# Splitting the tail of a down-projection three ways, and filling six tiles by halves behind a norm

### What does this kernel compute?

```python
def _rmsnorm(x, g):
    x32 = x.astype(jnp.float32)
    y = x32 * lax.rsqrt(jnp.mean(x32 * x32, axis=-1, keepdims=True) + EPS) * g.astype(jnp.float32)
    return y.astype(x.dtype)

def _layer(x, ...):
    m, ... = _mixer(_rmsnorm(x, norm_mix_pre[l]), ...)      # [xr|q|k|v|g] = h @ w_in, LRU, attention, @ w_out
    x = x + _rmsnorm(m, norm_mix_post[l])
    f, ffn_state = _conv_ffn(_rmsnorm(x, norm_ffn_pre[l]), ffn_prev, w_up[l], ffn_conv_w[l], ffn_conv_b[l], w_down[l])
    x = x + _rmsnorm(f, norm_ffn_post[l])

def _conv_ffn(h, prev, w_up, conv_w, conv_b, w_down):
    u = h @ w_up
    u, conv_state = _causal_dwconv(u, prev, conv_w, conv_b)
    val, gate = jnp.split(u, 2, axis=-1)
    return (jax.nn.gelu(gate, approximate=True) * val) @ w_down, conv_state
```

### What was edited?

Down-projection, passes 1 to 3: chunks 5, 6 and 7 (before: 6 and 7) are computed by halves of 256 positions. The stats of the first half of the norm behind it run inside the second half of chunk 5 (before: 6). In layer 0 the first-half stats of layer 1's input norm run inside the second half of chunk 7, before its matmul k = 24 (before: behind the whole down-projection). ScalarE's order follows, and VectorE makes the first half of `h` before the second half's residual (before: after two of its eight chunks). Behind the norm of the mixer's input (passes 1 to 3) and of the FFN's input, `first_tiles` fills six tiles (before: four).

```diff
     def tiles_of(p, i, oc):
-        return [(0, TP)] if p > 0 and i == "fpost" and oc < 6 else parts_of(p, 0, i)
+        return [(0, TP)] if p > 0 and i == "fpost" and oc < 5 else parts_of(p, 0, i)
...
             for k in range(nk):
-                if k == 8 and between:
-                    between()
+                if between and k == between[0]:
+                    between[1]()
...
             for l in range(DEPTH):
-                norm_stats(p, l, "mpre", 0)
+                if l == 0:
+                    norm_stats(p, l, "mpre", 0)
...
-                    first_tiles(p, l, "mpre", [(("xr", p, l, cc, s), wx, cc * 128, c0, n) for cc in ccs for s, (c0, n) in enumerate(subs)]
-                                + [(("k", p, l, kv, 0), wkv, kv * 128, 0, TP) for kv in kvs])
+                    tiles = [(("xr", p, l, cc, s), wx, cc * 128, c0, n) for cc in ccs for s, (c0, n) in enumerate(subs)]
+                    tiles[2:2] = [(("k", p, l, kv, 0), wkv, kv * 128, 0, TP) for kv in kvs]
+                    first_tiles(p, l, "mpre", tiles)
+                    if 3 in ccs:
+                        filled.reached["blk", p, "win", l, 0] = filled.count
...
                 def without_samples():
-                    first_heads((0, 1), (0, 1))
-                    heads("xr", 0, (2, 3))
+                    first_heads(range(4), (0, 1))
                     heads("q", 2, (0, 1))
                     gates(0)
                     gates(1)
...
-                        first_tiles(p, l, "fpre", [(("u", p, l, cc, s), wv[s], cc * 128, 0, TP) for cc in (0, 1) for s in "vg"])
-                    for cc in range(2 if pb == 0 else 0, 4):
+                        first_tiles(p, l, "fpre", [(("u", p, l, cc, s), wv[s], cc * 128, 0, TP) for cc in (0, 1, 2) for s in "vg"])
+                    for cc in range(3 if pb == 0 else 0, 4):
...
-                for oc in range(6):
+                for oc in range(5):
                     for s in range(len(tiles_of(p, "fpost", oc))):
                         down(oc, s)
-                down(6, 0)
-                down(7, 0)
-                down(6, 1, lambda: norm_stats(p, l, "fpost", 0))
-                down(7, 1)
+                for oc in (5, 6, 7):
+                    down(oc, 0)
+                down(5, 1, (8, lambda: norm_stats(p, l, "fpost", 0)))
+                down(6, 1)
+                down(7, 1, (24, lambda: norm_stats(p, l + 1, "mpre", 0)) if l + 1 < DEPTH else None)
                 norm_stats(p, l, "fpost", 1)
...
-                branch_out(p, l, "fpost", 6, 0)
-                branch_out(p, l, "fpost", 7, 0)
+                for oc in (5, 6, 7):
+                    branch_out(p, l, "fpost", oc, 0)
                 rstd_of(p, l, "fpost", 0)
+                branch_out(p, l, "fpost", 5, 1)
+                if l + 1 < DEPTH:
+                    squares(p, l, "fpost", 0, range(3))
                 branch_out(p, l, "fpost", 6, 1)
                 if l + 1 < DEPTH:
-                    squares(p, l, "fpost", 0, range(4))
+                    squares(p, l, "fpost", 0, range(3, 8))
+                    rstd_of(p, l + 1, "mpre", 0)
                 branch_out(p, l, "fpost", 7, 1)
                 rstd_of(p, l, "fpost", 1)
                 if l + 1 < DEPTH:
-                    squares(p, l, "fpost", 0, range(4, 8))
-                    rstd_of(p, l + 1, "mpre", 0)
...
-            residual(p, l, i, 1, (0, 1))
-            h_of(p, *nxt, 0)
-            residual(p, l, i, 1, range(2, 8))
+            if i == "fpost":
+                h_of(p, *nxt, 0)
+                residual(p, l, i, 1, range(8))
+            else:
+                residual(p, l, i, 1, (0, 1))
+                h_of(p, *nxt, 0)
+                residual(p, l, i, 1, range(2, 8))
             h_of(p, *nxt, 1)
```

### What does the profiler show before the change?

The page is one execution under the profiler, slowest core; times in us unless marked ns, Lnnn a source line. Parts: engine busy times, 40 slices in busy tenths (PEclk is TensorE's granted clock), DMA queues, the critical chain, the costliest instruction groups (busy, mean ns, idle before and its releaser), DMA issues.

```text
span 3166.8 us, 57753 instructions; the slowest of 8 cores (3133.0 to 3166.8 us)
## 1 busy us (share of the span) xinstructions
PE 2800.4 (88%) x16764; PEld 1532.8 (48%) x16990; DVE 2002.7 (63%) x3661; ACT 1818.1 (57%) x3431; POOL 1070.5 (34%) x2076
## 2 busy tenths in 40 slices
PE   5699997699998899989998889989997889988898
PEld 2355564355565354544445354545445454444544
DVE  3736945637935659375855659384865649375691
ACT  3645954536945558364755548354764538454682
POOL 1202631202622128231652217231552117421370
PEclk9899998899998999999999999999999989999998
DMA  7656893666894368937696369936696277844684
GB/s 148 107 77 102 140 153 58 107 88 102 142 167 97 64 115 158 158 67 123 111 173 126 66 109 157 163 62 122 114 170 122 55 133 134 151 80 82 112 154 94
DMA packets 109242, 369.46 MB, mean 117 GB/s; under 512 B 12040, under 2 KB 21832, under 8 KB 108680
## 3 DMA queue, kind: packets, MB, share of 16 engines
q0 software_dynamic: 98400, 332.44, 62.2%
q1 hardware_dynamic: 10536, 33.31, 3.8%
HBM read 685.88 MB, written 20.35 MB: 223 GB/s over the span
## 4 chain that ended last, share of the span: by engine, by line
PE 64%; DVE 10%; issue 10%; ACT 7%; DMA 4%; POOL 3%; DVEq 0%; ACTq 0%; SPq 0%; POOLq 0%
PE ps L437 39%; PE ps L795 6%; PE ps L807 6%; PE ps L464 3%; DMA wslot<-win_r 2%; PE ps L447 2%; DMA wslot<-wup_r 1%; DVE xc L1358 1%; DVE nmax L1404 1%; PE ps L427 1%; DVE mbuf L1304 1%; DVE h L1284 1%; POOL Ug L1850 1%; PE ps L848 1%; POOL wslot L1695 1%
## 5 line engine op out<-in xcount | busy, mean ns | idle before, releaser
L437 PE MATMUL ps<-h,wslot 128*128 128x512 bf16 (+1 forms) x4879 | 1048.9, 373 | 27.3 <-DMA wslot<-wup_r 12.0
L437 PEld LDWEIGHTS ps<-h,wslot 128*128 128x128 bf16 x4992 | 474.5, 99 | 589.0 <-issue 45.9
L437 PE MATMUL ps<-A,wslot 128*128 128x512 bf16 (+2 forms) x2920 | 464.6, 321 | 1.6 <-DVE A L1633 0.4
L1651 DVE SCALAR_TENSOR_TENSOR cvv<-Uv,smalls,cvv 128x512 f32<-128x512 f32 x512 | 381.3, 745 | 39.9 <-ACT cvv L1206 28.7
L1651 DVE SCALAR_TENSOR_TENSOR cvg<-Ug,smalls,cvg 128x512 f32<-128x512 f32 x512 | 381.6, 745 | 19.0 <-ACT cvg L1206 7.9
L437 PEld LDWEIGHTS ps<-A,wslot 128*128 128x128 bf16 x2944 | 289.7, 98 | 175.0 <-issue 5.5
L927 ACT ACTIVATE sq<-ps 128x256 bf16<-128x256 f32 (+2 forms) x220 | 94.5, 430 | 383.4 <-PE ps L437 381.8
L1296 DVE TENSOR_SCALAR mbuf<-ps,smalls 128x256 f32<-128x256 f32 (+1 forms) x92 | 45.6, 496 | 404.5 <-ACT sq L927 404.5
L795 PE MATMUL ps<-h,wslot 128*128 128x512 bf16 (+1 forms) x1242 | 261.1, 351 | 26.3 <-DMA wslot<-win_r 15.0
L1695 POOL DMA_DIRECT2D wslot<-wup_r x256 | 136.2, 548 | 214.6 <-PE ps L437 109.7
L464 PE MATMUL ps<-h,wslot 128*128 128x256 bf16 (+4 forms) x919 | 153.8, 341 | 56.5 <-DVE h L1284 56.5
(11 more groups left out here) (224 smaller groups left out, 4643.6 us busy)
## 6 DMA issues: line engine op xcount, KB each, us to landing
wslot<-wup_r POOLq DMA_DIRECT2D x256, 512.0 KB, 9.8
wslot<-win_r POOLq DMA_DIRECT2D x144, 512.0 KB, 9.2
wslot<-wdn_r POOLq DMA_DIRECT2D x128, 512.0 KB, 11.3
wslot<-wlo_r POOLq DMA_DIRECT2D x32, 512.0 KB, 12.1
wslot<-wao_r POOLq DMA_DIRECT2D x32, 512.0 KB, 7.3
wslot<-wout_r POOLq DMA_DIRECT2D x32, 512.0 KB, 10.3
tokx<-xp SPq DMA_DIRECT2D x4, 2048.0 KB, 23.4
yp<-tok SPq DMA_DIRECT2D x4, 2048.0 KB, 7.9
```

The source lines that it names most:

```text
L437: r = e.matmul(t[:, 0:n], wv[:, k, col:col + 128], src[:, k, c0:c0 + n], start=(k == 0), stop=(k == nk - 1))
L1651: e.scalar_tensor_tensor(out=cb, in0=U[s][ci][:, 62 + k:62 + k + TP], scalar=taps(l, k, jj), in1=cb, op0=ALU.mult, op1=ALU.add).then_inc(t ...
```

### What were the times without the change?

| | |
|---|---|
| time, median of 3 runs | 3170.22 us (3163.87 to 3581.95) |
| the profiled execution's own time | 3168.37 us |
| its span, slowest of 8 cores | 3166.8 us (others from 3133.0) |
| TensorE (PE) busy | 2800.4 us, 88% |
| VectorE (DVE) busy | 2002.7 us, 63% |
| ScalarE (ACT) busy | 1818.1 us, 57% |
| chain that ended last, PE | 64% |
| chain: matmuls of `first_tiles` / of `norm_stats` | 3% / 2% |
| idle of PE before `first_tiles` matmuls, until DVE had `h` | 56.5 us in all |
| idle of PE before `norm_stats` matmuls, until ACT had the squares | 31.1 us in all |

### What did the forecast say?

Behind the norms a chain through ScalarE and VectorE was taken to bind while TensorE idles. Terms of -4 (layer 1's input norm), +9 (layer 0's) and +4 (FFN's) gave about 9 us slower: 3178 us, range 3152 to 3192.

### What happened to the run time?

Run time went up by 1.1%.

The changed kernel is slower: its runs took 3200.08, 3201.1 and 3203.02 us, those of the kernel before 3163.39 to 3170.22 us; the ratio is 1.0112, 95% interval 1.0089 to 1.0135, so about 35 us. The forecast was 3178 us.

What follows compares the result with a forecast made beforehand.

Steps and rivals of the forecast that it cites:

- The FFN's input norm: Behind the FFN's norm, 8 times: TensorE gains 16 matmuls of idle time, ScalarE's tiles come 1.5 us later; some 4 us lost.
- rule for where the delay counts: FFN norm: 1.5 us lost where the next up-projection weights' transfer is last, say 5 times; elsewhere up to 1.7 us won.
- Layer 0's input norm: Passes 1 to 3: filling 48 matmuls brings xr and k 3.5 us later, gates and attention about 3 us; 9 us lost.
- Layer 1's input norm: Four times: early sums and first half of h save 2.8 us, 1.0 returns as sums; some 4 us won together.
- The first step: Layer 1's input norm: from down-projection end to second half of h, 14.3 us falls to about 11.5.
- the term of the second filling: Layer 1's input norm, passes 1 to 3: second filling grows from 32 to 48 matmuls, 3.65 to about 5.2 us.
- The other side: Strongest opposing case: attention absorbs the gates' delay, TensorE keeps full clock, all moved matmuls are won; near 3145 us.

### Why was the prediction right in its sign and wrong in its size?

The main cause of the measured outcome: behind the FFN's norm the first up-projection tiles reach ScalarE 20.0 us later in sum over the eight places (110.5 to 130.5 us behind the start of the filling), and what follows hangs mostly on that moment, not on how many tiles TensorE has ready. The stretch from the filling to the down-projection grew by 30.4 us in sum, of about 35 us lost. What lies behind the first copy took the other 10.4 us: about 4.7 until VectorE's last product, about 5.7 because TensorE, which starts the down-projection before that product is done, reached it with less in hand (36.7 us before in sum, 31.0 after). With four tiles put back there and the rest of the change kept, the kernel took 1.002 of the time before; with the six tiles alone added to the kernel before, 1.0105 (1.0002 to 1.0207); with all six tiles kept but the last two moved behind the sums and behind the first four tiles, 1.0032.

- *The FFN's input norm: tiles 1.5 us later, lost at 5 of 8 places, up to 1.7 us won at the others, together 4 us lost.* This is the step that failed: the direction was right, but the term was mis-sized, 30.4 us measured, and its rule for where the delay counts was wrong. Four things were missed. First, the delay was 2.5 us a place and not 1.5. Of the 20.0 us, 6.9 come from the first half, whose 48 matmuls stand ahead of the second half's sums, which then end 7.8 to 9.7 us behind the filling's start instead of 7.57 to 8.25; 13.1 come from the second half's 48 matmuls. Where the clock is low they cost more: 32 matmuls took 3.65 us at a granted clock of 1.00 and 6.40 us at 0.56. Second, the delay was to count only where the weights' transfer is last, at 5 of 8 places; it counted at 7, also at both of pass 0, where 4.2 and 4.0 us were lost while each wait for up-projection weights on the slowest core was 1.0 us or less. Third, nothing was won anywhere. TensorE's lead became a wait for weights: its waits for them went from 12.0 to 32.9 us on the slowest cores, since GpSimd issues them at the same distance from ScalarE's first copy in both kernels, about 13 us in passes 1 to 3. Fourth, such a wait of 3.7 us is followed by a stretch at a lower granted clock (0.72), where 20 matmuls took 6.16 us instead of 4.38; what that adds in all was not measured.
- *Layer 0's input norm: gates and attention 3 us later in each of three passes, 9 us lost.* The fillings did grow by 3.2, 3.9 and 3.3 us, and waits for the cast before the gates rose from 16.7 to 31.5 us in all. But the stretch from the input transposes to the branch matmuls grew by only 0, 0.7 and 1.9 us, 2.6 for 9 forecast: behind the filling 3.2, 2.5 and 1.8 us came back, although the gates came later. The term failed: attention absorbed most of the delay; what in it had the room was not tested.
- *Layer 1's input norm: 2.8 us saved, 1.0 back for the sums, 4 us won in all.* The stretch from the start of the down-projection to the branches changed by -1.0, +0.5, +0.1 and +2.4 us in passes 0 to 3, 2.0 lost for 4 won forecast. The first step came as forecast: in pass 1 the down-projection ends at 1342.28 and `h`'s second half starts at 1353.44, 11.2 us later, for 11.5 forecast and 14.3 before. Behind it the term of the second filling was mis-sized: 7.07 us, not 5.2, since part of it ran at the lower clock (granted 0.76 on average; the first filling's 48 took 5.40 us at 1.00). The rows, changed kernel (start, us, engine, line, what):

```profile
1341.24 1.04 PE L437 MATMUL ps<-A,wslot 128*128 128x256 bf16 x8
...
1353.44 3.26 DVE L1290 SCALAR_TENSOR_TENSOR h<-x,smalls,rstd 128x256 bf16<-128x256 f32 x8 [2.17 <-ACT rstd L919]
1354.08 7.07 PE L464 MATMUL ps<-h,wslot 128*128 128x256 bf16 x48 [1.88 <-DVE h L1290]
```

- *The other side: the gates' delay absorbed and the clock kept, near 3145 us.* The first half of that came true. The second did not: the mean granted clock fell, 0.953 to 0.948 on either die by the median of its cores. The new waits are the likely reason; no run separates them.

Adding up: 30.4 + 2.6 + 2.0 = 35.0 us. That the two terms of the input norms came to 4.6 us together, for -4 + 9 = 5 forecast, was luck: each was some 6 us off, in opposite directions. By the medians of the dies the cores' spans grew by some 37 to 43 us (3144.1 and 3142.6 before, 3181.3 and 3185.7 after), that of the slowest core by 32.8. What the sum leaves out are mainly the stretches from the branches to the output projection, up to 2.2 us each and 7 us in all, and layer 1's down-projections, 2.7 us; TensorE's waits for input weights, which lie in the former, grew from 15.0 to 18.9 us on the slowest cores, and the rest of the cause was not tested. The kernel with four tiles at the FFN norm is still 0.2% above before, which fits the 4.6 us of the two input norms, but was not split further.

What stays open is which of the two followers would bind alone, VectorE's pace or the weights that GpSimd issues behind ScalarE's copies. With the first block's transfers issued early, TensorE's wait only moved one block on (ratio 1.0106); with VectorE relieved of one of its four tap instructions for each chunk, the weights' wait stayed (1.0104). Both relieved at once was not run.

### What carries over to other kernels?

Work moved into an engine's idle time gains only if something behind it was waiting for that work. Ask first who takes the tiles, and when it gets the first one: filling more tiles side by side makes each of them ready later. If extra work is to use such a gap, put it behind everything that the next step hangs on, in both halves; then here it cost nothing measurable beyond the rest of the change, and gained nothing either.

### What did the runs show of the hardware?

Weight loads follow the engine that issues them. The two transfers that the third block waits for had landed 7.6 to 11.0 us after their issue (passes 1 to 3, all cores), and 7.5 to 10.1 us when issued 8 us earlier; what moved TensorE's start was the place of the issue in GpSimd's program, behind ScalarE's copies. Moving it from about 13.3 to 5.4 us behind the first copy moved the wait one block on; on the slowest cores it was then 2.5 to 5.0 us, for 3.7 to 6.9 us. The Trainium skill, "Perfetto Trace Analysis", section "Identifying the Most-Contended Engine", warns that matmul busy time says little about how close TensorE is to its limit; here it went from 2800.4 to 2814.4 us, 88% in both, while the kernel lost 35 us.
